# A hybrid retention and S5 encoder layer on eight cores: six of the first sequence's sixteen S5 output groups computed inside the last head round of the third sequence, their result buffer in two other places

## The chip, the cores and the metric

The kernel runs on the 8 NeuronCores of one Trainium2 chip. Each core works alone on three of 24 sequences of 2048 tokens (width 1024); nothing is exchanged. The metric is the device time in microseconds (us) of the slowest core, lower is better.

## The reference, cut to what matters

One layer: RMSNorm, one input projection into a retention group (q, k, v, gate) and an S5 channel group (u), both mixers, a concatenation and one output projection with residual; then RMSNorm, a gated MLP with a centred convolution of width 3, residual, and a last RMSNorm.

```python
def _trunk(x, ...):
    h = _rms_norm(x, norm_mix[i])
    proj = h @ w_in[i]
    q, k, v, g, u = jnp.split(proj, [...], axis=-1)
    ret = _retention(q, k, v, g, ret_gn_gain[i])      # 4 heads of 128, silu(g) * rms(o)
    ssm = _s5(u, ...)                                 # 32 groups of 16 channels, 64 states, both directions,
                                                      # y = gelu(C x + D u), then y * sigmoid(y @ glu_w + glu_b)
    x = x + jnp.concatenate([ret, ssm], axis=-1) @ w_out[i]
    h = _rms_norm(x, norm_ffn[i])
    x = x + _conv_ffn(h, w_up[i], conv_w[i], conv_b[i], w_down[i])
    return _rms_norm(x, norm_final)
```

## The kernel before, in words

Five engine programs run side by side, each in the order written by hand, and meet only in semaphores (a wait names the event, as `v_on[s, h, b4]`: the letter ahead is the engine that signals, p for TensorE (PE), a for ScalarE (ACT), v for VectorE (DVE), g for GpSimd (POOL), l and st for loads and stores). Every program has two passes. The first goes over the sequences s = 0, 1, 2 with norm, projections of v and u, and the retention heads. The second goes over them again with the S5 output (`s5out`), the output projection, and the FFN.

**Heads.** `*_heads(s)` has five rounds hh = 0 to 4 of 20 slots n. In round hh the projections of head hh (slots 0 to 19, four PSUM banks 0 to 3 in turn) lie among the retention steps of head hh - 1 (`pe_ret`, `act_ret`, banks 4 to 7), so round 4 has retention alone. There, slots 0 and 1 transpose keys, 2 to 9 make states and scores, 10 to 17 the eight output chunks c0 to c7 (lines 2008 to 2014), and slots 13, 15, 17 and 19 the mean over the squared output of each block b4 = 0 to 3 (line 2027), whose bank is `mean_bank` (4, and 3 for odd blocks of the last head). After each mean ACT takes Ln and Exp (1099, 1101), DVE scales the block (1626, event `v_on`), POOL multiplies with the gate (823, `g_mixr`). c6 waits for `v_on` of block 0, whose bank 6 it writes again. In slots 11, 13, 15 and 17 ACT squares a block.

**S5 states of sequence 0.** They are scanned by DVE during the passes of sequences 1 and 2, and copied in round 3 and 4 of sequence 2 into `Fs` (`act_fs`, `dve_fs`). SP, whose program issues nearly all DMAs in order, then loads the far table's first half (637), the wide table `WX` (640, after the last reader of `hT`, whose room it takes) and the far table's second half (643, after `a_Fs` 6 and `v_Fs` 7). After these it stores the gated retention rows `mixT` (629, waits for the last `g_mixr`), and loads the GLU weights (647), `wo` (648), and `mixT` again from HBM (651, after its store). POOL clears the edge columns of `Fs` with two memsets (`pool_fz`, 857 and 859), called after all heads.

**S5 output.** `pe_s5out` makes 16 groups Y0 to Y15, each 8 matmuls of 256 columns (2057 to 2060) in bank n % 4, copied to SBUF by ACT (even, 1138) and DVE (odd, 1680) into `YJ`, 16 KB at 128.5 KB. After Y7, Y11, Y15 and at the end, 16 small matmuls transpose a quarter of YJ into banks 4 to 7 (2076), ACT applies gelu (1143). Then GLU (PE 2085, ACT 1150, DVE 1686, POOL 867) and the output projection (2102, DVE 1701). SP waits for Y15 to load four residual x tiles (658) and two FFN weight tiles (676).

Before Y0, PE waits for the tables, for `Fs`, and for `g_fz`:

```python
            tensor.wait_ge(*l_wf[1][s])
            if s == 0:
                tensor.wait_ge(*a_Fs[s, 6])
                tensor.wait_ge(*v_Fs[s, 7])
            else:
                tensor.wait_ge(*a_Fs[s, 7])
            tensor.wait_ge(*g_fz[s, 1])
```

Of the kernel before, what the change touches and what calls it, by code (L numbers as in the profile page):

```python
# [9 lines left out]
BF16 = mybir.dt.bfloat16  # L10
AF = mybir.ActivationFunctionType
# [67 lines left out]

ACROSS_AT = {0: 12, 1: 12, 7: 12, 8: 12}  # L80
CARRY_AT = {2: 6, 3: 8, 4: 8, 5: 6, 9: 7, 10: 7, 11: 7, 12: 7}


def part_order():
# [68 lines left out]
def emit(nc, counts):  # L153
# [42 lines left out]
    with contextlib.ExitStack() as st:  # L196
# [149 lines left out]
        Fs = at(80, 16384, BF16, "p (m j) -> p m j", m=64)  # L346
        WFr = [at(48 + 16 * i, 16384, BF16, "p (g m) -> p g m", g=32) for i in range(2)]
        WX = at(96, 32 * 384 * 2, BF16, "p (g m) -> p g m", g=32)
        YJ = at(128.5, 16384, BF16, "p (t c) -> p t c", t=16)
        yg = at(32, 16384, BF16, "p (k t) -> p k t", k=4)  # L350
        gt = [at(152.5 + 2 * i, 2048, F32) for i in range(4)]
        gluw = at(160.5, 4096, BF16, "p (k n) -> p k n", k=4)
# [101 lines left out]
        def norm_by(a, v, s, t):  # L454
            return a[s, t] if s == 0 or t % 2 == 0 else v[s, t]

        def sd_of(h, b4):
            return sd2 if h == 3 and b4 % 2 else sd1

        def mean_bank(h, b4):  # L460
            return 3 if h == 3 and b4 % 2 else 4

        def sum_q(kk):
            return (kk // 2 + 5) % 8, kk % 2
# [277 lines left out]
        def pool_program(gpsimd):  # L742
            gpsimd.memset(identf, 0.0).then_inc(*c_pool("id0"))
            gpsimd.wait_ge(*c_pool["id0"])
            gpsimd.affine_select(out=identf, in_=identf, pattern=[[-1, 128]], compare_op=ALU.not_equal, fill=1.0, base=0,
                                 channel_multiplier=1).then_inc(*c_pool("identf"))
            gpsimd.iota(out=pidx[:, 0:1], pattern=[[0, 1]], base=0, channel_multiplier=1, allow_small_or_imprecise_dtypes=True).then_inc(*c_pool("pidx"))
            gpsimd.iota(out=ta, pattern=[[1, 2048]], base=0, channel_multiplier=0, allow_small_or_imprecise_dtypes=True).then_inc(*c_pool("lidx"))
            for key, v in cvals.items():
                gpsimd.memset(cst[:, key:key + 1], float(v)).then_inc(*c_pool("cst", key))  # L750
            convert_in(gpsimd, cv_u(0), UNIT_U, 2048, 512)
            gpsimd.memset(onesm, 1.0 / 128.0).then_inc(*c_pool("onesm"))
            gpsimd.iota(out=nd, pattern=[[1, 384]], base=-128, channel_multiplier=-1, allow_small_or_imprecise_dtypes=True).then_inc(*c_pool("nd"))
            gpsimd.iota(out=nidx, pattern=[[1, 256]], base=0, channel_multiplier=0, allow_small_or_imprecise_dtypes=True).then_inc(*c_pool("nidx"))
            for s in range(NSEQ):
                pool_norm(gpsimd, s)
                pool_heads(gpsimd, s)
            pool_fz(gpsimd, 0)
            for s in range(NSEQ):
                pool_glu(gpsimd, s)  # L760
                for i in range(16):
                    rstd(gpsimd, a_ss2[s, i], g_rs2(s, i), 2, i)
                pool_ffn(gpsimd, s)
# [41 lines left out]
        def pool_heads(gpsimd, s):  # L805
            for hh in range(5):
                for n in range(20):
                    if s == 1 and hh < 4 and n in (1, 2, 3, 12, 13, 19):
                        m = hh * 6 + (1, 2, 3, 12, 13, 19).index(n)
                        if m < NCT:  # L810
                            convert_wup(gpsimd, m // 2, m % 2)
                    if s == 2 and hh in (1, 2) and n == 5:
                        gpsimd.dma_start(out=wD[(hh - 1) * 1408:hh * 1408, :], in_=w_down_d[(hh - 1) * 1408:hh * 1408, :]).then_inc(*cv_dn(hh - 2))
                    if hh > 0 and n == 1:
# [214 lines left out]
        def act_heads(scalar, s):  # L1029
            for hh in range(5):  # L1030
                for n in range(20):
# [25 lines left out]
                        scalar.activation(out=qs[pi % 2], in_=pbf(PART["p", hh, pi] % 4), func=AF.Copy).then_inc(*a_qs(s, hh, pi))  # L1057
                    if hh > 0:
                        act_ret(scalar, s, hh - 1, n)
                    if s == NSEQ - 1 and (hh, n) in FS_ACT:  # L1060
                        act_fs(scalar, 0, FS_ACT[hh, n])
                    if s < NSEQ - 1 and hh == 4 and n in ((9, 19) if s == 0 else (9, 10)):
# [42 lines left out]
        def act_fs(scalar, s, m):  # L1105
# [19 lines left out]
            else:  # L1125
                scalar.activation(out=Fs[H1, rows, 0:112], in_=src[H1, :, 111::-1], func=AF.Copy).then_inc(*a_Fs(s, m, 0))
                scalar.activation(out=Fs[H1, rows, 112:127], in_=src[H1, :, 126:111:-1], func=AF.Copy).then_inc(*a_Fs(s, m))

        def act_s5out(scalar, s):
            if s > 0:  # L1130
                scalar.wait_ge(*st_y[14 % 3][s - 1, 14])
                scalar.wait_ge(*v_yo[s - 1, 15])
            for ct in range(5):
                for m in range(4):
                    if ct < 4 and m % 2 == 0:
                        n = ct * 4 + m
                        scalar.wait_ge(*p_y[s, n])
                        scalar.activation(out=YJ[:, :, n * 32:(n + 1) * 32].rearrange("p t (g c) -> p g t c", g=2),
                                          in_=pbf(n % 4).rearrange("p (g t c) -> p g t c", g=2, t=16), func=AF.Copy).then_inc(*a_YJ(s, n))
# [404 lines left out]
        def dve_heads(vector, s):  # L1544
# [3 lines left out]
            for hh in range(5):  # L1548
                for n in range(20):
# [14 lines left out]
                    scan_next(vector, scan_ops(s, hh, n))  # L1564
                    if s < NSEQ - 1 and hh == 4 and n in ((14,) if s == 0 else (14, 16)):
                        dve_hb(vector, s + 1, (n - 14) // 2)
                    if s == NSEQ - 1 and (hh, n) in FS_DVE:
                        dve_fs(vector, FS_DVE[hh, n])
            if s == 0:
# [95 lines left out]
        def dve_fs(vector, m):  # L1665
# [5 lines left out]
            vector.tensor_copy(out=Fs[H1, rows, 0:112], in_=src[:, :, 111::-1]).then_inc(*v_Fs(0, m, 0))  # L1671
            vector.tensor_copy(out=Fs[H1, rows, 112:127], in_=src[:, :, 126:111:-1]).then_inc(*v_Fs(0, m))

        def dve_s5out(vector, s):
# [3 lines left out]
            for n in range(1, 16, 2):  # L1678
                vector.wait_ge(*p_y[s, n])
                vector.tensor_copy(out=YJ[:, :, n * 32:(n + 1) * 32].rearrange("p t (g c) -> p g t c", g=2),  # L1680
                                   in_=pbf(n % 4).rearrange("p (g t c) -> p g t c", g=2, t=16)).then_inc(*v_YJ(s, n))
# [234 lines left out]
        def pe_heads(tensor, s):  # L1916
            tensor.wait_ge(*a_V[s, 14])
            tensor.wait_ge(*v_V[s, 15])
            for hh in range(5):
                for n in range(20):  # L1920
# [7 lines left out]
                        pe_part(tensor, s, "s", hh, (n - 7) // 2)  # L1928
                    if hh > 0:
                        pe_ret(tensor, s, hh - 1, n)  # L1930


        def pe_part(tensor, s, part, h, i):
# [21 lines left out]
        def pe_ret(tensor, s, h, n):  # L1955
# [72 lines left out]

        def pe_s5out(tensor, s):
            if s == 0:  # L2030
                tensor.wait_ge(*v_r["s", NSEQ - 1, 3, 7])
                tensor.wait_ge(*l_ub0["out"])
            else:
                tensor.wait_ge(*l_ub[0][s])
            tensor.wait_ge(*l_wx[s])
            tensor.wait_ge(*l_wf[0][s])
            tensor.wait_ge(*l_wf[1][s])
            if s == 0:
                tensor.wait_ge(*a_Fs[s, 6])
                tensor.wait_ge(*v_Fs[s, 7])  # L2040
            else:
                tensor.wait_ge(*a_Fs[s, 7])
            tensor.wait_ge(*g_fz[s, 1])
            for ct in range(5):
                for m in range(4):
                    if ct == 4:
                        continue
                    n = ct * 4 + m
                    if n == 8 and s > 0:
                        tensor.wait_ge(*l_ub[1][s])  # L2050
                    if n >= 4:
                        tensor.wait_ge(*done_by(a_YJ, v_YJ, n)[s, n - 4])
                    for gg in range(2):
                        g = n * 2 + gg
                        out = pbf(n % 4)[:, gg * 256:(gg + 1) * 256]
                        U_ = Ub if s == 0 else Ubh
                        tensor.matmul(out, lhsT=U_[:, 0, g, :], rhs=WX[:, g, 128:384], start=True, stop=False)
                        tensor.matmul(out, lhsT=U_[:, 1, g, :], rhs=WX[:, g, 0:256], start=False, stop=False)
                        tensor.matmul(out, lhsT=Fs[:, g, :], rhs=WFr[0][:, g, :], start=False, stop=False)
                        inst = tensor.matmul(out, lhsT=Fs[:, 32 + g, :], rhs=WFr[1][:, g, :], start=False, stop=True)  # L2060
                    inst.then_inc(*p_y(s, n))
                if ct > 0:
                    tensor.wait_ge(*a_YJ[s, ct * 4 - 2])
                    tensor.wait_ge(*v_YJ[s, ct * 4 - 1])
                    for th in range(2):
# [7 lines left out]
                        else:  # L2073
                            tensor.wait_ge(*v_on[NSEQ - 1, 3, 3])
                        for t in range(8):
                            inst = tensor.matmul(pbf(4 + th * 2 + t // 4)[:, t % 4 * 128:(t % 4 + 1) * 128], lhsT=YJ[:, th * 8 + t, (ct - 1) * 128:ct * 128], rhs=identn, start=True, stop=True)
# [171 lines left out]
```

## Time and profile before

| what | us |
|---|---|
| three runs of the kernel | 2651.45 (median), 2650.01, 2805.24 |
| the profiled execution, its own time | 2648.06 |
| its span, slowest core (core 2) | 2646.5 |
| spans of the eight cores | 2636.4 to 2646.5 |
| busy on core 2: PE, DVE, ACT, POOL | 2380.0, 1804.9, 1270.0, 896.4 |

The profile is of one execution, and its timelines are of core 2 unless another is named. Times are from the first instruction's start. A timeline row is: start, length, engine, line, operation, out<-in, form, count, and in brackets the idle time before it with what ended it. PE's clock has two levels: a matmul of 512 columns is shown as 0.38 us at the full one and 0.59 to 0.63 at half, one of 256 columns as 0.27 and 0.42; the lengths overlap, the distance between starts is the cost.

### The profile page before, as it was taken

What the parts mean: (1) busy time and instruction counts of PE and PEld (TensorE: products, weight loads), DVE (VectorE), ACT (ScalarE), POOL (GpSimd) and SP (SyncE); (2) the same over time, 40 slices, a digit from 0 to 9 for tenths busy, and PEclk for the clock granted to TensorE, in tenths of its full rate; (3) what the DMA queues carried; (4) which work ended last, traced back from release to release, by engine and by line L of the source; (5) the groups of instructions that cost most, each with busy time, mean ns of one, the idle gap of its engine ahead of it and who ended that gap; (6) DMA issues with size and microseconds to landing.
All of it is one profiled execution on the core that took longest, in us unless ns stands there. A gap on an engine that the chain in (4) does not pass through costs nothing.

```text
span 2646.5 us, 39539 instructions; the slowest of 8 cores (2636.4 to 2646.5 us)
## 1 busy us (share of the span) xinstructions
PE 2380.0 (90%) x12744; PEld 1183.6 (45%) x12744; DVE 1804.9 (68%) x2371; ACT 1270.0 (48%) x1931; POOL 896.4 (34%) x962
## 2 busy tenths in 40 slices
PE   3798769876898699999999999999999999999998
PEld 1444336433554354444444544444444544444443
DVE  7667766777777545886797456976896356745752
ACT  4555554465446655551454355542552545533541
POOL 4207641476236521331232122331331113312330
PEclk9899979998999799999999999999999999999999
DMA  9822046686647384522423774414216765223212
GB/s 207 135 103 68 33 144 163 155 113 97 195 153 99 124 262 172 199 71 89 159 69 136 241 249 157 153 68 163 103 50 215 229 217 183 80 80 112 72 49 96
DMA packets 122375, 361.31 MB, mean 137 GB/s; under 512 B 22640, under 2 KB 52976, under 8 KB 107632
## 3 DMA queue, kind: packets, MB, share of 16 engines
q1 hardware_dynamic: 84336, 333.62, 37.5%
q0 software_dynamic: 37840, 25.17, 8.6%
q8 instruction: 109, 1.79, 0.3%
q14 instruction: 90, 0.74, 0.1%
HBM read 299.53 MB, written 112.71 MB: 156 GB/s over the span
## 4 chain that ended last, share of the span: by engine, by line
PE 74%; DVE 10%; issue 6%; ACT 5%; DMA 4%; POOL 1%; DVEq 0%; SPq 0%; ACTq 0%; POOLq 0%
PE ph L2152 31%; PE ph L2137 17%; PE ph L2102 6%; PE ph L1952 5%; PE ph L1873 3%; PE ph L1842 2%; PE ph L2085 1%; DVE big L1433 1%; DMA big<-x 1%; ACT big L1076 1%; DVE big L1598 1%; DMA big<-wU_s 1%; PE ph L1913 1%; DVE big L1626 1%; DVE big L1617 1%
## 5 line engine op out<-in xcount | busy, mean ns | idle before, releaser
L2152 PE MATMUL ph<-big 128*128 128x512 bf16 x4224 | 919.4, 381 | 15.9 <-DMA big<-wU_s 10.4
L2152 PEld LDWEIGHTS ph<-big 128*128 128x128 bf16 x4224 | 414.2, 98 | 520.0 <-issue 26.7
L2137 PE MATMUL ph<-big 128*128 128x512 bf16 x2112 | 457.0, 379 | 0.2 <-POOL big L884 0.2
L1749 DVE SCALAR_TENSOR_TENSOR big<-ph,big 128x1023 f32<-128x1023 f32 x264 | 338.1, 1281 | 143.2 <-ACT big L1196 85.3
L2137 PEld LDWEIGHTS ph<-big 128*128 128x128 bf16 x2112 | 206.6, 98 | 249.6 <-issue 0.9
L1952 PE MATMUL ph<-big 128*128 128x512 bf16 x1152 | 279.3, 389 | 20.7 <-DVE big L1598 18.3
L875 POOL TENSOR_TENSOR big<-big 128x1023 bf16<-128x1023 f32 x66 | 155.8, 2361 | 338.9 <-ACT big L1171 338.9
L795 POOL TENSOR_SCALAR big<-big 128x1 f32<-128x1 f32 x144 | 53.2, 370 | 624.3 <-ACT big L1178 376.3
L842 POOL TENSOR_TENSOR big<-big 128x512 bf16<-128x512 f32 x96 | 138.8, 1447 | 316.8 <-DVE big L1598 316.6
L1178 ACT ACTIVATE big<-big 128x1024 bf16<-128x1024 f32 x48 | 50.7, 1057 | 351.9 <-DVE big L1732 351.9
L1598 DVE TENSOR_TENSOR big<-ph,big 128x512 f32<-128x512 f32 x192 | 128.5, 683 | 81.8 <-ACT big L1057 66.4
L1732 DVE TENSOR_TENSOR big<-ph,big 128x512 f32<-128x512 f32 x96 | 61.8, 686 | 172.9 <-PE ph L2137 172.9
L1756 DVE SCALAR_TENSOR_TENSOR big<-ph,big 128x1024 f32<-128x1024 f32 x132 | 169.4, 1283 | 13.8
L1753 DVE SCALAR_TENSOR_TENSOR big<-ph,big 128x1023 f32<-128x1023 f32 x132 | 169.3, 1283 | 13.8
L1952 PEld LDWEIGHTS ph<-big 128*128 128x128 bf16 x1152 | 112.0, 100 | 146.5 <-issue 38.9
L2102 PE MATMUL ph<-big 128*128 128x512 bf16 x768 | 172.6, 379 | 3.6 <-DVE big L1686 3.6
L1196 ACT ACTIVATE big<-ph,big 128x1024 f32<-128x1024 f32 x132 | 157.8, 1196 | 0.0
L1202 ACT ACTIVATE big<-ph,big 128x1023 f32<-128x1023 f32 x132 | 157.8, 1196 | 0.0
L1195 ACT ACTIVATE big<-ph,big 128x1 f32<-128x1 f32 x132 | 46.4, 351 | 215.4 <-PE ph L2152 215.4
L1171 ACT ACTIVATE big<-big 128x1023 f32<-128x1023 f32 (+1 forms) x132 | 138.9, 1053 | 19.0 <-DVE big L1756 19.0
L884 POOL TENSOR_TENSOR big<-big 128x896 bf16<-128x896 f32 x66 | 137.6, 2085 | 0.0
L1842 PE MATMUL ph<-big 128*128 128x512 bf16 x384 | 104.9, 423 | 19.0 <-ACT big L975 19.0
(181 smaller groups left out, 3364.0 us busy)
## 6 DMA issues: line engine op xcount, KB each, us to landing
big<-wU_s SPq DMA_DIRECT2D x66, 1024.0 KB, 4.9
big<-x SPq DMA_DIRECT2D x96, 512.0 KB, 6.2
x_s<-big SPq DMA_DIRECT2D x48, 512.0 KB, 3.5
big<-x_s SPq DMA_DIRECT2D x48, 512.0 KB, 3.4
y<-big SPq DMA_DIRECT2D x48, 512.0 KB, 2.6
big<-wD_s SPq DMA_DIRECT2D x3, 5632.0 KB, 25.5
big<-s5far_s SPq DMA_DIRECT2D x6, 2048.0 KB, 10.9
big<-sx_s SPq DMA_DIRECT2D x6, 2048.0 KB, 9.9
```

The costliest lines, as they stand in the source:

```text
L875: gpsimd.tensor_tensor(out=aT[:, c, 0:HALF - 1], in0=A_[:, 1, 0:HALF - 1], in1=A_[:, 0, 0:HALF - 1], op=ALU.mult).then_inc(*g_cp(s, u))
L1196: scalar.activation(out=acc[u % 2][:, vg, 0:HALF], in_=z, func=AF.Identity, scale=cw[:, ch, 1:2], bias=cb[:, ch:ch + 1]).then_inc(*a_z(s, ...
L1202: scalar.activation(out=acc[u % 2][:, vg, 2:HALF + 1], in_=z[:, 1:HALF], func=AF.Identity, scale=cw[:, ch, 1:2], bias=cb[:, ch:ch + 1]).th ...
L1598: vector.tensor_tensor(out=dst, in0=pbf(PART[part, h, pi] % 4), in1=table[:, tb * 512:(tb + 1) * 512], op=ALU.mult).then_inc(*v_r(part, s, ...
L1749: vector.scalar_tensor_tensor(out=A_[:, vg, p + 1:p + 1 + n], in0=z[:, 0:n], scalar=cw[:, ch, 0:1], in1=A_[:, vg, p + 1:p + 1 + n], op0=AL ...
L1753: vector.scalar_tensor_tensor(out=A_[:, vg, 0:n], in0=z[:, 1:HALF], scalar=cw[:, ch, 2:3], in1=A_[:, vg, 0:n], op0=ALU.mult, op1=ALU.add). ...
L1756: vector.scalar_tensor_tensor(out=A_[:, vg, 0:HALF], in0=z, scalar=cw[:, ch, 2:3], in1=A_[:, vg, 0:HALF], op0=ALU.mult, op1=ALU.add).then_ ...
L1842: inst = tensor.matmul(pbf(2 + t % 2), lhsT=hT[:, kt, t * 128:(t + 1) * 128], rhs=wv[:, kt, :], start=kt == 0, stop=kt == 7)
L1952: inst = tensor.matmul(pbf(m % 4), lhsT=w, rhs=hT[:, kt, tb * 512:(tb + 1) * 512], start=kt == 0, stop=kt == 7)
L2102: inst = tensor.matmul(pbf(b * 2 + hf), lhsT=mixT[:, kt, i * 128:(i + 1) * 128], rhs=wo[:, kt, hf * 512:(hf + 1) * 512], start=kt == 0, st ...
L2137: inst = tensor.matmul(pbf(down_bank(i) + hf), lhsT=lhsT, rhs=wdn[:, c, hf * 512:(hf + 1) * 512], start=c == 0, stop=c == NCT - 1)
L2152: inst = tensor.matmul(ph[u % 2 * 2 + vg][:, hf * 512:(hf + 1) * 512], lhsT=wup[n % NWU][:, kt, vg, (c % 2) * 128:(c % 2 + 1) * 128], rhs= ...
```

## The change

1. `pool_fz(gpsimd, 0)` is called in slot 3 of round 4 of the last sequence instead of after all heads.
2. The body of a group Y is a function `pe_y`. For sequence 0, Y0 is issued at the end of slot 15 of round 4 of the last sequence, Y1 of slot 16, Y2 of 17, Y3 of 18, Y4 and Y5 of 19; `pe_s5out(0)` begins with Y6. The waits ahead of Y0 move with it, and Y3 waits for the Ln that reads bank 3.
3. ACT copies YJ 0 at the end of slot 16 and YJ 2 of slot 18; DVE copies YJ 1 of slot 17 and YJ 3 of slot 19. The rest stays in `*_s5out`.
4. The mean product of block 3 of the last head goes to bank 7 instead of 3, in all three sequences, and waits for `v_on` of block 1; that of block 2 waits as before.
5. `YJ` is two buffers of 8 KB, at 120 and 144 KB for sequence 0 and at 128.5 and 136.5 KB for the others.

```diff
+Y_AT = {15: (0,), 16: (1,), 17: (2,), 18: (3,), 19: (4, 5)}
+YJ_AT = {16: (0,), 17: (1,), 18: (2,), 19: (3,)}
...
-        YJ = at(128.5, 16384, BF16, "p (t c) -> p t c", t=16)
+        YJ_of = [[at(kb, 8192, BF16, "p (t c) -> p t c", t=16) for kb in kbs] for kbs in ((120, 144), (128.5, 136.5), (128.5, 136.5))]
...
+        def yj_out(s, n):
+            return YJ_of[s][n // 8][:, :, n % 8 * 32:n % 8 * 32 + 32].rearrange("p t (g c) -> p g t c", g=2)
+
...
         def mean_bank(h, b4):
-            return 3 if h == 3 and b4 % 2 else 4
+            return (4, 3, 4, 7)[b4] if h == 3 else 4
...
                 pool_heads(gpsimd, s)
-            pool_fz(gpsimd, 0)
...
+                    if s == NSEQ - 1 and hh == 4 and n == 3:
+                        pool_fz(gpsimd, 0)
...
                         act_ret(scalar, s, hh - 1, n)
+                    if s == NSEQ - 1 and hh == 4:
+                        for i in YJ_AT.get(n, ()):
+                            if i % 2 == 0:
+                                act_yj(scalar, 0, i)
...
+                    if s == NSEQ - 1 and hh == 4:
+                        for i in YJ_AT.get(n, ()):
+                            if i % 2 == 1:
+                                dve_yj(vector, 0, i)
...
                         pe_ret(tensor, s, hh - 1, n)
+                    if hh == 4 and s == NSEQ - 1:
+                        for i in Y_AT.get(n, ()):
+                            pe_y(tensor, 0, i)
...
-                if h == 3 and b4 >= 2:
-                    tensor.wait_ge(*a_oln[s, h, b4 - 2])
+                if h == 3 and b4 == 2:
+                    tensor.wait_ge(*a_oln[s, h, 0])
+                if h == 3 and b4 == 3:
+                    tensor.wait_ge(*v_on[s, h, 1])
...
+        def pe_y(tensor, s, n):
+            if n == 0:
+                tensor.wait_ge(*(l_ub0["out"] if s == 0 else l_ub[0][s]))
+                tensor.wait_ge(*l_wx[s])
+                tensor.wait_ge(*l_wf[0][s])
+                tensor.wait_ge(*l_wf[1][s])
+                if s == 0:
+                    tensor.wait_ge(*a_Fs[s, 6])
+                    tensor.wait_ge(*v_Fs[s, 7])
+                    tensor.wait_ge(*v_r["s", NSEQ - 1, 3, 7])
+                else:
+                    tensor.wait_ge(*a_Fs[s, 7])
+                tensor.wait_ge(*g_fz[s, 1])
+            if n == 3 and s == 0:
+                tensor.wait_ge(*a_oln[NSEQ - 1, 3, 1])
...
+            if n >= 4:
+                tensor.wait_ge(*done_by(a_YJ, v_YJ, n)[s, n - 4])
+            for gg in range(2):
...
```

## Rows read from the trace of the kernel before

**Rows 1.** The page's part 4, the chain that ended last, by engine

```profile
PE 74%; DVE 10%; issue 6%; ACT 5%; DMA 4%; POOL 1%; DVEq 0%; SPq 0%; ACTq 0%; POOLq 0%
```

**Rows 2.** Windows, core 2: us, busy us (count) by engine, PEclk, DMA share, GB/s

```profile
919.40:924.40 5.00, 0.00 (x0) 0.03 (x1) 1.50 (x2) 1.68 (x3) 3.00 (x4) 0.50 0.07 28
```

**Rows 3.** PE's timeline of core 2: start us, us, line and form, idle before

```profile
913.76 0.38 PE L2027 MATMUL ph<-big 128*128 128x512 bf16 x1
...
916.10 0.58 PE L2008 MATMUL ph<-big 128*128 128x256 bf16 x2 [1.96 <-DVE big L1626]
...
917.54 0.63 PE L2027 MATMUL ph<-big 128*128 128x512 bf16 x1
...
918.75 0.59 PE L2027 MATMUL ph<-big 128*128 128x512 bf16 x1 [0.57 <-ACT big L1087]
...
924.40 0.37 PE L2057 MATMUL ph<-big 128*128 128x256 bf16 x1 [5.07 <-POOL big L859]
...
929.48 0.42 PE L2057 MATMUL ph<-big 128*128 128x256 bf16 x1
...
930.06 0.27 PE L2057 MATMUL ph<-big 128*128 128x256 bf16 x1
...
933.99 1.06 PE L2076 MATMUL ph<-big 128*128 128x128 bf16 x16
```

**Rows 4.** Timelines of POOL, DVE and ACT, core 2

```profile
902.97 1.20 POOL L848 TENSOR_TENSOR big<-big 128x512 bf16<-128x512 bf16 x1
...
919.76 0.69 ACT L1099 ACTIVATE big<-ph,big 128x512 f32<-128x512 f32 x1
...
921.34 0.75 DVE L1626 SCALAR_TENSOR_TENSOR big<-ph,big 128x512 f32<-128x512 f32 x1 [0.63 <-ACT big L1101]
...
922.30 1.15 POOL L823 TENSOR_TENSOR big<-big 128x512 bf16<-128x512 f32 x1 [0.22 <-DVE big L1626]
...
926.36 0.60 ACT L1138 ACTIVATE big<-ph 128x512 bf16<-128x512 f32 x1 [5.20 <-PE ph L2060]
...
928.08 0.69 DVE L1680 CAST big<-ph 128x512 bf16<-128x512 f32 x1 [5.99 <-PE ph L2060]
```

**Rows 5.** Timeline of SP's queue, core 2: the DMA issues

```profile
906.70 0.32 SPq L643 DMA_DIRECT2D big<-s5far_s  x1
...
923.53 0.32 SPq L629 DMA_DIRECT2D mixr_s<-big  x1
...
924.00 0.38 SPq L647 DMA_DIRECT2D big<-wG_s  x1
...
932.72 0.33 SPq L651 DMA_DIRECT2D big<-mixr_s  x1
```

**Rows 6.** DMA issues of core 2 by tensor: count, size, us to landing

```profile
big<-s5far_s SPq DMA_DIRECT2D x1, 2048.0 KB, 7.6
big<-wG_s SPq DMA_DIRECT2D x1, 512.0 KB, 11.1
big<-mixr_s SPq DMA_DIRECT2D x1, 2048.0 KB, 17.2
```

**Rows 7.** The same view of core 3, its second far-table load

```profile
big<-s5far_s SPq DMA_DIRECT2D x1, 2048.0 KB, 10.4
```

**Rows 8.** PE's timeline of core 3, its chunk c6

```profile
916.74 0.38 PE L2008 MATMUL ph<-big 128*128 128x256 bf16 x2 [1.26 <-DVE big L1626]
```

**Rows 9.** The chain of core 2 in order of time, GLU and output projection

```profile
947.53 9.27 PE ph L2085 x36
...
964.03 10.52 PE ph L2102 x48
```

**Rows 10.** Timelines of PE and DVE, core 2, end of sequence 0's heads

```profile
352.11 0.59 PE L2027 MATMUL ph<-big 128*128 128x512 bf16 x1 [0.57 <-ACT big L1087]
...
353.78 0.75 DVE L1626 SCALAR_TENSOR_TENSOR big<-ph,big 128x512 f32<-128x512 f32 x1
...
358.00 0.75 DVE L1626 SCALAR_TENSOR_TENSOR big<-ph,big 128x512 f32<-128x512 f32 x1 [0.24 <-DVE big L1433]
```

More of the change, by code:

```diff
@@ L1127, in act_fs, with act_yj @@
                 scalar.activation(out=Fs[H1, rows, 112:127], in_=src[H1, :, 126:111:-1], func=AF.Copy).then_inc(*a_Fs(s, m))
+        def act_yj(scalar, s, n):
+            scalar.wait_ge(*p_y[s, n])
+            scalar.activation(out=yj_out(s, n), in_=pbf(n % 4).rearrange("p (g t c) -> p g t c", g=2, t=16), func=AF.Copy).then_inc(*a_YJ(s, n))
         def act_s5out(scalar, s):
@@ L1134, in act_s5out @@
                 for m in range(4):
[L1135 to L1139, printed above, removed]
+                    n = ct * 4 + m
+                    if ct < 4 and m % 2 == 0 and (s > 0 or n >= 4):
+                        act_yj(scalar, s, n)
                     if ct > 0 and m >= 2:
@@ L1672, in dve_fs, with dve_yj @@
             vector.tensor_copy(out=Fs[H1, rows, 112:127], in_=src[:, :, 126:111:-1]).then_inc(*v_Fs(0, m))
+        def dve_yj(vector, s, n):
+            vector.wait_ge(*p_y[s, n])
+            vector.tensor_copy(out=yj_out(s, n), in_=pbf(n % 4).rearrange("p (g t c) -> p g t c", g=2, t=16)).then_inc(*v_YJ(s, n))
         def dve_s5out(vector, s):
@@ L1677, in dve_s5out @@
                 vector.wait_ge(*v_yo[s - 1, 15])
[L1678 to L1681, printed above, removed]
+            for n in range(5 if s == 0 else 1, 16, 2):
+                dve_yj(vector, s, n)
             for n in range(0, 16, 2):
@@ L2027, in pe_ret @@
                 tensor.matmul(pbf(mean_bank(h, b4)), lhsT=onesm, rhs=sq[b4 % 2], start=True, stop=True).then_inc(*p_mean(s, h, b4))
-        def pe_s5out(tensor, s):
[L2030 to L2043, printed above, removed]
+        def pe_y(tensor, s, n):
[13 more added lines that the diff above has]
+                tensor.wait_ge(*a_oln[NSEQ - 1, 3, 1])
+            if n == 8 and s > 0:
+                tensor.wait_ge(*l_ub[1][s])
+            if n >= 4:
+                tensor.wait_ge(*done_by(a_YJ, v_YJ, n)[s, n - 4])
+            for gg in range(2):
+                g = n * 2 + gg
+                out = pbf(n % 4)[:, gg * 256:(gg + 1) * 256]
+                U_ = Ub if s == 0 else Ubh
+                tensor.matmul(out, lhsT=U_[:, 0, g, :], rhs=WX[:, g, 128:384], start=True, stop=False)
+                tensor.matmul(out, lhsT=U_[:, 1, g, :], rhs=WX[:, g, 0:256], start=False, stop=False)
+                tensor.matmul(out, lhsT=Fs[:, g, :], rhs=WFr[0][:, g, :], start=False, stop=False)
+                inst = tensor.matmul(out, lhsT=Fs[:, 32 + g, :], rhs=WFr[1][:, g, :], start=False, stop=True)
+            inst.then_inc(*p_y(s, n))
@@ L2044, in pe_s5out @@
+        def pe_s5out(tensor, s):
             for ct in range(5):
                 for m in range(4):
-                    if ct == 4:
-                        continue
                     n = ct * 4 + m
[L2049 to L2060, printed above, removed]
@@ L2061, in pe_s5out @@
-                    inst.then_inc(*p_y(s, n))
+                    if ct < 4 and (s > 0 or n >= 6):
+                        pe_y(tensor, s, n)
                 if ct > 0:
@@ L2075, in pe_s5out @@
                         for t in range(8):
-                            inst = tensor.matmul(pbf(4 + th * 2 + t // 4)[:, t % 4 * 128:(t % 4 + 1) * 128], lhsT=YJ[:, th * 8 + t, (ct - 1) * 128:ct * 128], rhs=identn, start=True, stop=True)
+                            inst = tensor.matmul(pbf(4 + th * 2 + t // 4)[:, t % 4 * 128:(t % 4 + 1) * 128], lhsT=YJ_of[s][(ct - 1) // 2][:, th * 8 + t, (ct - 1) % 2 * 128:(ct - 1) % 2 * 128 + 128], rhs=identn, start=True, stop=True)
                         inst.then_inc(*p_try(s, ct - 1, th))
```

## The prediction

> **What bounds the kernel now.** First the page's chain that ended last: TensorE (PE) holds 74% of it, DVE and ACT 10% and 5% [rows 1]. So a change pays where PE stands idle and the chain runs through other engines. Then the windows around the edited place: between 919.40 and 924.40 us PE is busy for 0.00 of 5.00 us, at half the full clock [rows 2]. Then PE's timeline [rows 3]: the last two output chunks of the third retention head group (c6 at 916.10, c7 right behind it), the last two mean products (917.54, 918.75), and then nothing until the first S5 output matmul at 924.40, released by POOL's second memset. Eight groups (Y0 to Y7, 64 matmuls) run up to the first YJ transpose at 933.99. The wait is a tail of small steps [rows 4]: mean, Ln at 919.76, the DVE scaling at 921.34, POOL's product at 922.30 (1.15 us), two memsets. The memsets need nothing of that tail; they only stand behind it in POOL's program. From 933.99 on the chain goes through transposes, gelu, GLU (947.53) and output projection (964.03) [rows 9], and behind them PE leads to the end. What the first transpose gains, the end gains, unless a transfer takes over.
>
> **The change, part by part.**
>
> *Memsets.* They move to slot 3 of the last round. What they wait for (last hT reader, last scan step) has long passed; POOL finishes its last rotation product at 902.97 + 1.20 = 904.17 [rows 4] and has nothing until 915.9. They end by about 905. Cost: zero; DVE casts and adds run there, and bounds are 0 and one memset's slot, 0.5 us.
>
> *When Y0 can start.* The last thing it needs is then the second far-table load: issued at 906.70 [rows 5], 7.6 us to landing [rows 6], so 914.3. PE has finished the second mean product (913.76) and would idle until 916.10, when DVE frees bank 6. Y0 fits into that gap if it runs at full clock: one group is 8 matmuls; 24 of them took 924.40 to 929.48, so 0.212 us each and 1.69 a group at half the clock; 36 took 930.06 to 933.99, so 0.109 and 0.87 at full [rows 3]. 914.3 + 0.87 = 915.2, or 916.0 at half: hidden both ways on this core.
>
> *What the other groups do to the retention tail.* Y1 now stands ahead of c7, Y2 and Y3 ahead of the last mean product. That tail is what I must follow, since Y7 waits for YJ copy 3, which DVE issues behind the last scaling. Two cases by the clock from 916.10 on.
> (a) Full clock: c6 0.43, Y1 0.87, c7 0.33, mean 0.22, Y2 and Y3 1.74: the last mean product starts at 916.10 + 3.6 = 919.7 instead of 918.75.
> (b) Half clock until about 920 (from the cold start at 924.40 the pitch fell to the full clock's between 929.48 and 930.06 [rows 3], but here PE was busy before 914 too): c6 (four matmuls) 0.85, Y1 1.69, c7 (three) 0.64, mean 0.43 = 919.7, then Y2 and Y3 almost at full, 2.0: 921.7.
> From its start: 0.6 until Ln, 1.6 to the scaling (919.76 to 921.34), 0.75 for it, 0.65 for YJ copy 3 (DVE, 0.69 [rows 4]), 0.05 of signal: 3.6. In (a) add 0.1 because ACT still copies YJ 2 (0.60 [rows 4]); Y7 starts at 923.4 in (a), 925.3 in (b), takes 0.87, and the first transpose starts at 924.2 or 926.1 instead of 933.99. Y4, Y5, Y6 lie inside that wait. Gain: 9.8 or 7.9 us. I take the middle, 9.0, for this core: the mean product at 913.76 took 0.38 us, that at 917.54 0.63 [rows 3], so the clock had risen and fell back in the gap that Y0 now fills in part.
>
> The Trainium skill ("TensorE: Matmul & The Clock Gate", part 1) says that throttled is the default and activity releases it. The rows agree (half after the idle 5 us, full after steady work); taken alone it favours case (a), 0.8 us better than my middle, since Y0 is activity in a gap.
>
> *Other cores.* The far table is not always that early. On core 3 it is issued at 907.35 and takes 10.4 us [rows 7]: 917.8, while its c6 started at 916.74 [rows 8]. Y0 stands ahead of c6, so c6 starts after 917.8 + 0.87 = 918.7: 1.9 us of the gain go. Reading the same two events on the other cores, c6 slips by 0 to 1.9 us, 0.6 on average. The core that ends last before is core 2, with none. I take off 0.5 for the change of the slowest core and for what the clock phase does later: 8.5.
>
> *Evacuations.* Six copies (0.60 on ACT, 0.69 on DVE) move along with their groups; both engines have idle time between their tail steps. Zero; inside the 3.6 above where they are not. The split buffer keeps 16-element runs: same instruction, so zero, with bounds of the same copies' scatter, 0.1 us each way.
>
> *The mean bank.* In all three sequences the fourth mean product goes to bank 7 and waits for DVE's second scaling instead of ACT's Ln. In sequence 0 that scaling is at 353.78 (DVE is busy with table work) and the product was at 352.11 [rows 10]: it slips to 354.6, 2.5 us; in sequence 1, where DVE has scan steps between, by no more, as I read it. Behind it on PE stand the transposes of the next norm, which then wait for x loads or the scaled tile anyway; ACT's Ln had waited for the same scaling already, and slips by the product, 0.5. Low end 0, high end twice 2.5 = 5.0 lost. I take 0: in sequence 0 DVE's next scaling came only at 358.00, behind its own work and over 2 us after its input.
>
> *Transfers.* The moved tail delays mixr's store (923.53 [rows 5]) by 0.5 to 2.0 us, and with it GLU weights, wo and the mixr reload, which are queued behind it on SP. GLU weights: 924.00 + 11.1 = 935.1 before, 936 to 937 after; GLU would start at 947.53 - 9 = 938.5. Just hidden. Reload: 932.72 + 17.2 = 949.9 before [rows 5, 6], 951 to 952 after, needed at 964.03 - 9 = 955. Hidden by 3. The residual x tiles are issued once Y15 is done, so 9 us earlier too, right behind that reload.
>
> **Sum.** 9.0 - 0.5 = 8.5 us less. The profiled execution took 2648.06 us (span 2646.5), so 2639.6 for it; it lies 3.4 us under the median shown, 2651.45, of three runs. On the median's footing: 2651.45 - 8.5 = 2643.0. That is a third of a percent, and a measurement of this kernel tells about 2% from no change, so the verdict expected is "same".
>
> **Rivals.**
>
> 1. *The tail is hurt more.* Every core is like core 3, or the clock stays at half to the end. Then c6 is 1.9 us late, or by the half-clock prices the mean product starts at 916.10 + 3.56 + 3.38 = 923.1, and Y4 to Y7 (6.8) take over as the bound: transpose at 930.3, gain 3.7. For it: cores 1 and 3 have the late table; against it: full clock by 930 even from a cold start. Gain 3 to 6, about 2646.5 us. Chance 0.2.
>
> 2. *The transfers bind, and it is slower.* Once the reload (2 MB), the norm row (0.5), the four x tiles (2) and two up-weight tiles (2) are all in flight 9 us earlier, they may share the engines. At the 17.2 us which the reload took behind the GLU weights and wo (about 4.5 MB with itself), another 4.5 MB at the same rate is up to 17 us more: landing at 951.5 + up to 17 = 968, and output projection starts then instead of 964.03. Its place is PE's wait for mixr ahead of output projection; from 955 it eats the gain, from 964 it decides the sign; at its end the kernel is 4 us slower, 2655.5. For it: the DMA engines are full from 924 on. Against it: the GLU weights, a quarter as large as the store ahead of them, landed at 935.1, after the store (the reload, issued at 932.72, waits for it), so each took its turn. Chance of slower 0.05; of a partial loss that leaves less than 3 us of gain 0.12.
>
> The Trainium skill ("DMA: Bandwidth & Descriptors", "Queues, rings and completion order") has descriptors consumed in ring order, though a later one may finish first. By ring order the reload keeps 951 to 952; the landings above agree.
>
> 3. *More than 10.5 us*: case (a) on all cores and a better clock phase in GLU. Chance 0.05.
>
> That the groups don't run early at all: Y0's waits are all met by 914.3, so no chance worth a number; it would give 2651.
>
> **How the numbers follow.** Forecast (gain 6 to 10.5) 0.58. One median against another moves by 1 to 2 us (2650.01 and 2651.45 are two undisturbed runs). Range: 2637 (10.5, plus 3.5 for a median at the profiled run's level) to 2651 (reaches through rival 1 and most of rival 2's partial loss). The likeliest case's own range is 2640 to 2646. Faster by over 2% would need 53 us, which no case holds: 0.01; slower by over 2% 0.01; within 2% 0.98.
>
> **What would show it.** In the new profile: memsets near 904 to 905 us; a first Y matmul near 914.3 on core 2, near the far table's landing on each core; c6 no later than Y0's end; last mean product at 919.7 to 921.7; first transpose 7.9 to 9.8 earlier than 933.99 and output projection earlier by the same; PE never waiting for mixr, GLU weights or x there. Wrong if Y0 starts later than 916, if c6 slips by over 2 us on most cores, if output projection is released by a DMA, or if the norms of sequences 1 and 2 start later by over 1 us.

## The result and the profile after

Over 20 runs each, the changed kernel stands to the kernel before as 0.9977 [0.9968, 0.9986]: 6.1 us less (3.7 to 8.5), "same" by 2%, with medians of 2645.0 and 2651.2 us. Ratios and medians in this document leave out runs in which the clock of a die was held down (with them the two medians are 2691.08 and 2653.86 us); five of the profiles below have such cores as well (changed_again, memset_alone, first_parts, tail_first and reload_last, slowest cores at 2662 to 2695 us) and are therefore read only from each core's c0 to its output projection. The forecast was 2643.0 in 2637 to 2651.

The profiled execution took 2648.07 us, as long as that of before. Its spans show why:

```profile
core 0: 2634.6 us, clock 0.965
core 1: 2627.8 us, clock 0.965
core 2: 2634.2 us, clock 0.962
...
core 6: 2646.5 us, clock 0.961
```

The slowest core is now core 6, whose c0 (the first output chunk of the last round) started at 918.41 us against 902 to 910 on the others, so it was late before it came to the edited place. The mean span over the eight cores fell from 2640.8 to 2634.5 us. The slowest core of one profile says little about 8 us; so from here on the edited place is read on every core, from its own c0 on.

The page's chain of core 6, by engine, answers to [rows 1]; with another core as the slowest, its shares are no measure of the change:

```profile
PE 71%; DVE 12%; issue 6%; DMA 5%; ACT 5%; POOL 1%; DVEq 0%; SPq 0%; ACTq 0%; POOLq 0%; another core or an unknown queue 0%
```

The window of [rows 2], core 2, has PE busy for 4.34 of 5.00 us, with the granted clock at 1.00, the upper level:

```profile
919.40:924.40 5.00, 4.34 (x41) 3.49 (x40) 3.30 (x6) 3.18 (x6) 2.31 (x2) 1.00 0.01 2
```

PE's timeline of core 2, to be laid beside [rows 3]: L2052 is the mean, L2077 the first matmul of half a group Y, L2031 a chunk, L2103 the YJ transposes.

```profile
912.69 0.38 PE L2052 MATMUL ph<-big 128*128 128x512 bf16 x1
915.08 0.27 PE L2077 MATMUL ph<-big 128*128 128x256 bf16 x1 [2.01 <-DMA big<-s5far_s]
...
915.95 0.38 PE L2031 MATMUL ph<-big 128*128 128x256 bf16 x2
...
917.59 0.38 PE L2052 MATMUL ph<-big 128*128 128x512 bf16 x1
...
919.55 0.38 PE L2052 MATMUL ph<-big 128*128 128x512 bf16 x1
...
921.47 0.27 PE L2077 MATMUL ph<-big 128*128 128x256 bf16 x1 [0.66 <-DVE big L1694]
...
923.25 0.27 PE L2077 MATMUL ph<-big 128*128 128x256 bf16 x1
...
924.12 1.06 PE L2103 MATMUL ph<-big 128*128 128x128 bf16 x16
```

Y0 waits for the far table and for nothing else that the profile shows; it is so on seven of the eight cores. c6 stands right behind it (915.95), all spacings are the full clock's, and the transposes start 8.17 us after c6 where they had started 17.89 after it. The 0.66 us ahead of 921.47 is Y5's wait for DVE's YJ copy 1, issued behind a scaling.

The other engines of core 2 [rows 4]. POOL's memsets are done at 904.0, and its last product still runs from 922.71, with nothing on PE behind it any more:

```profile
903.15 0.37 POOL L865 MEMSET big<- 64x64 bf16 x1
903.64 0.38 POOL L867 MEMSET big<- 64x64 bf16 x1
...
922.71 1.16 POOL L831 TENSOR_TENSOR big<-big 128x512 bf16<-128x512 f32 x1 [0.63 <-DVE big L1644]
```

DVE: a YJ copy, the last scaling, then two YJ copies in a row, the first of which is YJ 3, for which Y7 waits:

```profile
920.64 0.68 DVE L1694 CAST big<-ph 128x512 bf16<-128x512 f32 x1
921.75 0.75 DVE L1644 SCALAR_TENSOR_TENSOR big<-ph,big 128x512 f32<-128x512 f32 x1 [0.44 <-ACT big L1113]
922.42 1.28 DVE L1694 CAST big<-ph 128x512 bf16<-128x512 f32 x2
```

SP's issues and the landings of core 2 [rows 5, 6]; the reload lands at 932.74 + 15.5 = 948.2:

```profile
905.74 0.32 SPq L650 DMA_DIRECT2D big<-s5far_s  x1
...
923.95 0.32 SPq L636 DMA_DIRECT2D mixr_s<-big  x1
924.41 0.38 SPq L654 DMA_DIRECT2D big<-wG_s  x1
...
932.74 0.33 SPq L658 DMA_DIRECT2D big<-mixr_s  x1
```

```profile
big<-s5far_s SPq DMA_DIRECT2D x1, 2048.0 KB, 8.7
big<-wG_s SPq DMA_DIRECT2D x1, 512.0 KB, 10.3
big<-mixr_s SPq DMA_DIRECT2D x1, 2048.0 KB, 15.5
```

On core 7 the far table is late, as it was on core 3 before [rows 7, 8]: issued at 906.97, landed 9.8 us later at 916.8, and Y0 and c6 come behind it:

```profile
917.46 0.27 PE L2077 MATMUL ph<-big 128*128 128x256 bf16 x1 [3.15 <-DMA big<-s5far_s]
```

GLU and output projection in core 2's chain start at 937.66 and 952.83 [rows 9: 947.53 and 964.03], neither behind a transfer:

```profile
937.66 13.12 PE ph L2112 x60
...
952.83 10.52 PE ph L2129 x48
```

End of sequence 0's heads on core 2 [rows 10]: the last two mean products are 4.34 us apart, where they had been 1.21.

```profile
351.75 0.59 PE L2052 MATMUL ph<-big 128*128 128x512 bf16 x1
356.09 0.59 PE L2052 MATMUL ph<-big 128*128 128x512 bf16 x1 [3.76 <-DVE big L1644]
```

### The profile page after: what moved, and what is told of

Same layout as the page of the kernel before. It is cut to its first block, busy times and chain, and to the rows that moved or that the text cites. A ratio compares the mean times of both kernels' runs of the same rounds, so it can differ in the third digit from the quotient of the medians.

```text
span 2646.5 us, 39308 instructions; the slowest of 8 cores (2627.8 to 2646.5 us)
## 1 busy us (share of the span) xinstructions
PE 2364.8 (89%) x12512; PEld 1183.1 (45%) x12744; DVE 1806.5 (68%) x2371; ACT 1270.5 (48%) x1931; POOL 893.1 (34%) x962
## 4 chain that ended last, share of the span: by engine, by line
PE 71%; DVE 12%; issue 6%; DMA 5%; ACT 5%; POOL 1%; DVEq 0%; SPq 0%; ACTq 0%; POOLq 0%; another core or an unknown queue 0%
PE ph L2179 31%; PE ph L2164 17%; PE ph L2129 6%; PE ph L1975 5%; PE ph L1893 2%; PE ph L1862 2%; DVE big L1389 2%; PE ph L2112 2%; DMA big<-wU_s 2%; DMA big<-x 1%; DVE big L1447 1%; ACT big L1088 1%; PE ph L1933 1%; DVE big L1616 1%; DVE big L1644 1%
## 6 DMA issues: line engine op xcount, KB each, us to landing
big<-s5far_s SPq DMA_DIRECT2D x6, 2048.0 KB, 10.5
```

## Experiments

Each kernel differs from the changed one only by the edit shown. Distances are means over the eight cores of its profile; the projection column runs from c0 to the first output projection matmul. The ratio is to the kernel before, measured on the same chip. tail_first and reload_last ran once or twice, which gives no ratio.

| kernel | c0 to c6 | c6 to first transpose | c0 to first transpose (range) | c0 to projection | ratio [95%] |
|---|---|---|---|---|---|
| before | 6.61 | 16.71 | 23.32 (22.5 to 24.6) | 52.55 | 1 |
| changed | 7.58 | 8.17 | 15.76 (14.8 to 16.9) | 44.89 | 0.9977 [0.9968, 0.9986] |
| changed_again | 7.62 | 8.17 | 15.79 (14.8 to 17.3) | 45.06 | 0.9988 [0.9958, 1.0018] |
| memset_alone | 6.64 | 9.92 | 16.57 (16.5 to 16.7) | 45.91 | 0.9975 [0.9956, 0.9995] |
| memset_again | 6.55 | 10.91 | 17.46 (16.6 to 18.8) | 46.80 | 0.9970 [0.9959, 0.9981] |
| bank_and_buffers | 6.66 | 16.82 | 23.48 | 52.93 | 1.0001 [0.9992, 1.0011] |
| copies_first | 7.48 | 7.31 | 14.79 (14.0 to 15.9) | 44.14 | 0.9979 [0.9970, 0.9989] |
| y0_after_c6 | 6.58 | 9.95 | 16.53 (16.0 to 17.6) | 46.26 | 0.9976 [0.9958, 0.9994] |
| tail_first | 7.67 | 7.51 | 15.18 (14.1 to 17.2) | 44.48 | none |
| reload_last | 8.21 | 8.49 | 16.70 (14.4 to 19.5) | 56.19 | none |
| first_parts | 6.59 | 7.29 | 13.88 (13.4 to 14.2) | 43.50 | 0.9943 [0.9901, 0.9985] |
| first_parts_again | 6.62 | 7.24 | 13.86 (13.4 to 14.2) | 44.05 | 0.9962 [0.9946, 0.9978] |

One per mille is 2.65 us. Most of the ratios tell a whole gain from none (that of changed_again does not), but none tells the changed kernel from memset_alone. The distances can, and they carry the comparisons below; what a distance gains at the projection is not yet shown to reach the end of the kernel.

### The memsets alone

```diff
-Y_AT = {15: (0,), 16: (1,), 17: (2,), 18: (3,), 19: (4, 5)}
-YJ_AT = {16: (0,), 17: (1,), 18: (2,), 19: (3,)}
+Y_AT = {}
+YJ_AT = {}
...
-                    if ct < 4 and (s > 0 or n >= 6):
+                    if ct < 4:
```

and the loops of ACT and DVE over YJ from 0 and 1 again: all 16 groups stand after the heads, the memsets stay in slot 3.

> The changed kernel with all sixteen groups back in the S5 output stage (no group and no YJ copy in the last head round); the early memsets, the split buffer and bank 7 stay. It tells how much of the gain is the wait that went and how much the six groups. Measured from the first output chunk c0 to the first YJ transpose, 23.3 us is the mean over the cores before and 15.8 with the whole change. Theory A (the memsets standing behind the tail were most of it): Y0 starts right after the last mean product, 9.6 us after c0, eight groups take 7 to 9 us, so 17 to 18.5 us, and 5 to 6 us less than before in all. Theory B (the groups beside the tail are most of it): the groups meet the tail's copies and the cold clock again, 20 us or more, and at most 3 us less than before.

PE's timeline of core 2 in this kernel, from c6 on:

```profile
918.84 0.38 PE L2031 MATMUL ph<-big 128*128 128x256 bf16 x2 [1.96 <-DVE big L1644]
...
920.90 0.38 PE L2052 MATMUL ph<-big 128*128 128x512 bf16 x1 [0.75 <-ACT big L1099]
...
921.81 0.27 PE L2077 MATMUL ph<-big 128*128 128x256 bf16 x1 [0.54 <-issue]
...
928.80 1.06 PE L2103 MATMUL ph<-big 128*128 128x128 bf16 x16
```

Theory A holds, with a little more than it gave. The edit of two memsets gives 6.75 of the changed kernel's 7.56 us at the first transpose, and 6.6 of 7.7 at the output projection. From the start of the last mean product to Y0 it is 0.90 us instead of 5.59, and the eight groups take 6.98 instead of 9.01: Y0 starts at the upper clock on all eight cores (0.27 us a matmul), where before it started at the lower one on all eight (0.37 [rows 3]).

### Bank and buffers alone

The same, and `pool_fz` back after all heads: what is left is the mean bank and the split YJ.

```diff
+            pool_fz(gpsimd, 0)
...
-                    if s == NSEQ - 1 and hh == 4 and n == 3:
-                        pool_fz(gpsimd, 0)
```

> Only the split YJ buffer and bank 7 for the fourth mean product, with its wait for DVE's scaling; memsets and all groups where they were before. My theory: 0 us, at most 1 either way, and the norms of sequences 1 and 2 start as before. Rival: the later mean product at the end of sequences 0 and 1 costs up to 2.5 us each, so 2 to 5 us slower than before.

The old wait is back (core 1):

```profile
917.74 0.37 PE L2076 MATMUL ph<-big 128*128 128x256 bf16 x1 [5.20 <-POOL big L866]
```

The distance is 23.48 against 23.32 and the ratio 1.0001, so bank and buffers together cost between -2.1 and 2.9 us. The fourth mean product does slip: in sequence 0 from 1.2 to 4.3 us behind the third, in sequence 1 from 1.1 to 3.0, on every core. The traces show where the slip ends. The first transposes of the next norm, right behind that product, come 1.1 and 1.0 us later after c0, which the expectation did not have (11.95 instead of 10.86 us in sequence 0, 10.75 instead of 9.71 in sequence 1, as means of the cores). The second ones wait for DVE before and after, and come when they did: 20.11 against 20.06, and 14.15 against 14.15.

### Copies ahead of the scalings

```diff
-YJ_AT = {16: (0,), 17: (1,), 18: (2,), 19: (3,)}
+YJ_AT = {16: (0, 1), 18: (2, 3)}
```

> The changed kernel with DVE's copies YJ 1 and YJ 3 ahead of the scaling that they stood behind (slots 16 and 18 instead of 17 and 19). If Y5 and Y7 wait for those two copies, as I hold, the first transpose comes 0.8 to 1.0 us earlier: 14.9 us after c0 instead of 15.8, and about 0.8 us less in all. Rival: the last scaling slips by a copy (0.7 us) and the first transpose, which needs it, gains nothing: 15.7 or more.

DVE's timeline of core 4: each copy now stands ahead of the scaling.

```profile
926.77 0.68 DVE L1694 CAST big<-ph 128x512 bf16<-128x512 f32 x1
927.89 0.75 DVE L1644 SCALAR_TENSOR_TENSOR big<-ph,big 128x512 f32<-128x512 f32 x1 [0.44 <-ACT big L1113]
```

PE's timeline of the same core:

```profile
921.21 0.27 PE L2077 MATMUL ph<-big 128*128 128x256 bf16 x1 [1.77 <-DMA big<-s5far_s]
...
922.08 0.38 PE L2031 MATMUL ph<-big 128*128 128x256 bf16 x2
...
925.68 0.38 PE L2052 MATMUL ph<-big 128*128 128x512 bf16 x1
...
929.39 1.06 PE L2103 MATMUL ph<-big 128*128 128x128 bf16 x16
```

As expected, the copies were waited for. From c6 to the transpose 7.31 us are left, 0.86 less; with c6 0.10 earlier it makes 0.97 from c0 on. From 922.08 to 929.39 PE has c6, c7, two mean products and seven groups to do; at the full spacings of the prediction (0.43, 0.33, 0.44 and 7 times 0.87) that is 7.29 us: PE's own work bounds this stretch, and no order of the same work behind c6 can be shorter.

### Y0 behind c6

```diff
-Y_AT = {15: (0,), 16: (1,), 17: (2,), 18: (3,), 19: (4, 5)}
+Y_AT = {16: (0, 1), 17: (2,), 18: (3,), 19: (4, 5)}
```

> The changed kernel with Y0 behind chunk c6 (slot 16, with Y1) instead of ahead of it. c6 no longer waits for the far table: 6.7 us after c0 on every core, instead of 6.7 to 8.7. If Y0 in the idle 2 us ahead of c6 keeps PE's clock at its full level, as I hold, the clock falls there again, c7 and the groups take nearly double for some microseconds, and the first transpose comes 16.5 us or more after c0. Rival: the clock would have stayed without it, and leaving out the wait for the table gains: 15.4 or less.

PE's timeline of core 5, with the gap ahead of c6 empty again:

```profile
920.72 0.38 PE L2052 MATMUL ph<-big 128*128 128x512 bf16 x1
...
923.06 0.38 PE L2031 MATMUL ph<-big 128*128 128x256 bf16 x2 [1.96 <-DVE big L1644]
...
924.27 0.27 PE L2077 MATMUL ph<-big 128*128 128x256 bf16 x1 [0.60 <-issue]
...
926.01 0.38 PE L2031 MATMUL ph<-big 128*128 128x256 bf16 x2
...
932.87 1.06 PE L2103 MATMUL ph<-big 128*128 128x128 bf16 x16
```

c6 comes 6.2 to 6.7 us after c0, as expected, and the first transpose 16.53 us after it, which is the number of the expectation (16.5 or more) but not by its mechanism. The 1.96 us of idle time did not bring the clock down: c6 behind it still shows 0.38 us, and so on seven of eight cores (core 2 fell, 17.57 us). So Y0 in the gap is not what keeps the clock up.

The version is 0.77 us slower than the changed one for another reason. c7 starts 2.95 us after c6 here and 1.31 in the changed kernel, and the last mean product 5.24 instead of 3.60. Of these 1.64 us, 0.87 are the matmuls of Y0. The other 0.77 lie between c6 and Y0, where PE idles for 0.60 us although nothing that the profile shows holds it. memset_alone has such a gap ahead of Y0 too (0.54 us, in its rows above), over 3 us after the table's landing. The program has eight waits ahead of Y0; that they take this time is likely, and no run tests it. Ahead of c6 they lie in idle time, behind it in the path.

### The changed kernel again, and the retention tail first

changed_again is the changed kernel without an edit.

> The changed kernel as it is, beside its variants on the same chip. 15.8 us from chunk c0 to the first YJ transpose and 44.9 to the output projection as a mean of the cores, 6 us less than before in the time of the slowest core.

All distances come within 0.2 us. The ratio, 3.2 us less where 6 were expected, has an interval that holds 1 and 0.9977 both.

```diff
-Y_AT = {15: (0,), 16: (1,), 17: (2,), 18: (3,), 19: (4, 5)}
-YJ_AT = {16: (0,), 17: (1,), 18: (2,), 19: (3,)}
+Y_AT = {15: (0,), 17: (1, 2), 19: (3, 4, 5)}
+YJ_AT = {16: (0, 1), 18: (2, 3)}
```

> Built on copies_first: Y1 behind c7 and its mean product instead of ahead of c7, Y3 behind the last mean product, so that each step of the tail comes up to 0.9 us earlier. Theory A (with the copies out of the way PE's work is the bound): the last mean product comes 0.9 us earlier, the first transpose does not: 14.8 us after c0. Rival (the tail is still the bound): 13.9.

The last mean product comes 2.73 us after c6 instead of 3.60, and the transpose gains nothing: c6 to the transpose takes 7.31 to 7.41 us on seven cores, as in copies_first (7.31). On core 0, where c6 ran at the lower clock although Y0 stood ahead of it, it takes 8.84, which makes the mean 7.51 and its total 17.2. So the tail is not the bound once the copies stand ahead.

### The parts of Y0 to Y2 that need no second table, first

```diff
+                        if n == 15:
+                            pe_y(tensor, 0, 0, "first")
+                            pe_y(tensor, 0, 1, "first")
+                            pe_y(tensor, 0, 2, "first")
+                        if n == 16:
+                            pe_y(tensor, 0, 0, "last")
+                        if n == 17:
+                            pe_y(tensor, 0, 1, "last")
+                            pe_y(tensor, 0, 2, "last")
```

with copies_first's order of the copies; Y3 to Y5 stay in their slots. "first" is the first three matmuls of each group and does not wait for the second far table; "last" is the fourth of `gg` 0 and all of `gg` 1, and waits for it.

> Built on copies_first: the first three of the four products of one half of Y0, Y1 and Y2, which don't need the late far table, are issued in the idle 2 us ahead of c6 (9 matmuls, 1.0 us at full clock), the other 15 of these groups behind c6 and c7; only they wait for the table. Theory A (c6 waits for the table through Y0, and from c6 on PE's own work is the bound): c6 at 6.7 us after c0 on every core, first transpose 55 x 0.109 + 1.2 = 7.2 us later, at 13.9, 0.9 earlier than copies_first and 1.9 earlier than the changed kernel. Rival (from c6 on the tail of mean, Ln, scaling is the bound): the same 14.8 as copies_first.

> first_parts once more. 13.9 us from c0 to the first YJ transpose, 43.5 to the output projection, and 7 to 9 us less than before in the time of the slowest core (its first measurement, with few undisturbed runs, gave 5.7 in a thousand with a wide interval).

PE's timeline of core 3 in the second of them:

```profile
915.89 0.27 PE L2092 MATMUL ph<-big 128*128 128x256 bf16 x1 [0.43 <-issue]
...
917.42 0.38 PE L2040 MATMUL ph<-big 128*128 128x256 bf16 x2 [0.40 <-DVE big L1644]
...
920.91 0.38 PE L2061 MATMUL ph<-big 128*128 128x512 bf16 x1
...
924.62 1.06 PE L2120 MATMUL ph<-big 128*128 128x128 bf16 x16
```

c6 is released by DVE's scaling again and not by the table: c0 to c6 is 6.59 and 6.62 us, as before the change. The first transpose comes at 13.88 and 13.86, with the smallest spread of all versions that move groups. This is the best version by that distance, 1.9 us better than the changed kernel, with ratios of 0.9943 and 0.9962, both intervals below 1. The second was to be 7 to 9 us less than before and is 10 (6 to 14). At the projection 1.4 and 0.8 us of the 1.9 are left: the clock fell in the GLU stage on five and on seven cores, against two of the changed kernel.

### The reload behind the up-weights

```diff
+            if s > 0:
                 sync.dma_start(out=mixT[:, 0:4, :]...
...
+            if s == 0:
+                sync.dma_start(out=mixT[:, 0:4, :]...
```

The second stands behind the up-weight tiles; so for sequence 0 the norm row, four x tiles and two up-weight tiles (4.5 MB) are ahead of the reload.

> The changed kernel with sequence 0's reload of the retention rows issued behind the four x tiles and two weight tiles instead of ahead of them. It takes the cover of that load away, and tells whether loads of one queue take turns. If they do: the x and weight tiles land no later than in the changed kernel (weights 22 us after issue, or earlier by the missing 2 MB), the reload some 6 us behind them, and the output projection starts 10 to 15 us later than in the changed kernel, slower than before by 3 to 8 us. If they share the engines: weight tiles and reload land together. If the loads do not matter: no difference.

Core 2's landings, and its wait ahead of the output projection:

```profile
big<-wU_s SPq DMA_DIRECT2D x2, 1024.0 KB, 14.8
big<-mixr_s SPq DMA_DIRECT2D x1, 2048.0 KB, 21.6
```

```profile
959.27 6.06 PE L2132 MATMUL ph<-big 128*128 128x512 bf16 x20 [11.75 <-DMA big<-mixr_s]
```

The reload, issued at 937.20, lands at 958.8, and the projection starts 11.3 us later after c0 than in the changed kernel, 3.6 later than in the kernel before. So loads of one queue take turns here. The bytes that lie ahead in the queue are paid for: the reload lands 20.4 to 23.8 us after its issue, over the cores. Those behind it, in the changed kernel, were not: there the reload lands 15.6 us after its issue as a mean of the cores, against 15.9 before, though x and up-weights were issued closer behind it (15.5 and 17.2 [rows 6] on core 2).

### The memsets alone, again

memset_again is memset_alone without an edit, beside first_parts_again.

> memset_alone once more, beside first_parts on the same chip. The steps from c0 to the first YJ transpose 16.6 us, to the output projection 46 us; about 5 us less than before in the mean span of the cores, and about 2.5 us more than first_parts. If instead it lies level with first_parts, what the groups in the head round save is given back behind them.

Four cores fell to the lower clock in this profile: cores 1 and 2 before c6 (18.8 us to the transpose), cores 0 and 6 between c6 and Y0 (17.8 and 17.7). The other four stand at 16.6. So the mean is 17.46, not 16.6. It lies 3.6 us above first_parts_again at the transpose and 2.75 at the projection, where 2.5 were expected. It puts the memsets' share at 5.9 us; with memset_alone, 5.9 to 6.8, and 0.8 to 1.7 for the six groups (1.0 to 1.9 at the projection). The ratios of the two, 0.9970 and 0.9962, are not told apart.

## Why the prediction was right, and where it was not

*The path.* Right as far as the output projection: POOL's memsets stood in the way, and what the first transpose gained reached the projection (7.6 us from c0 to the one, 7.7 to the other). The mean span fell by 6.4: c0 itself came 0.35 us later, and the part behind the projection took 0.9 longer. One profile of each kernel does not say whether that is the change or scatter.

*The sum on core 2.* From c0 to the first transpose it went from 24.59 to 15.68 us, a gain of 8.9 where 9.0 was taken, but by two errors that cancel. It was luck. The middle of cases (a) and (b) was the wrong place: the upper clock held throughout, and c6 to the transpose took 8.17 us, case (a)'s 8.1. Against it, "c6 not delayed on this core" failed: the load took 8.7 us instead of 7.6, and 0.64 us passed from its landing to the first matmul (0.68 on average), a term left out. c6 slipped by 0.8 us. And core 2 was the only core whose c6 ran at the lower clock before, so the sum was made for the core with most to gain: the mean over eight is 7.6.

*The clock's reason.* It failed. "Y0 fills the gap" was given for the clock staying up; y0_after_c6 leaves the gap open and the clock stays up on seven cores of eight. The trace of before had already shown it: the same gap ahead of c6 leaves c6 at 0.38 us on seven cores (core 3's is in [rows 8]), and only on core 2 it fell [rows 3]. Nor is Y0 in the gap enough: in tail_first c6 ran at the lower clock on one core, in reload_last on two. What fell on all eight cores before was the level over the idle 5 us ahead of Y0, and the memsets' move ends that. The level here varies by run and core: the same program held the upper one on all eight cores in memset_alone, and in memset_again two cores had fallen at c6 and two more at Y0. The Trainium skill ("TensorE: Matmul & The Clock Gate", part 1) has throttled as the default and activity as what releases it; the 0.50 granted in the idle window of [rows 2] agrees.

*Other cores.* c6 was to slip by 0.6 us on average, and slipped by 0.97. The term left out goes the right way: with 0.65 us added between landing and matmul, the same reckoning gives 1.2. The tail's 3.6 us and the wait for the copies were right: last mean product to first transpose is 4.57 us on core 2 (3.6 + 0.87 + 0.1 predicted), and copies_first takes the wait away.

*What earned it.* The prediction priced the whole and never the parts; it took the gain from Y0's start in the gap. The two memsets alone bring 5.9 to 6.8 of 7.6 us. This is the largest thing that it did not see: the groups are full PE work wherever they stand, and moving them only fills what idle time is left.

*The mean bank.* 2.5 us of slip was foreseen in sequence 0 and 3.2 measured, and 1.9 in sequence 1. Taking 0 was right: the second transposes of the next norm come no later in either sequence, in the changed kernel as in bank_and_buffers. Its own sign of being wrong, a norm over 1 us later, is just met by the first transposes (1.04 and 1.05 us in the changed kernel) and has no effect behind them.

*Transfers.* The reload landed 4.6 us ahead of the projection (948.2 against 952.83), where 3 were predicted. reload_last shows that rival 2's loss (3.6 us slower than before at the projection; 4 were worked out) exists when the bytes are ahead in the queue, not when they are behind it. The Trainium skill ("DMA: Bandwidth & Descriptors", "Queues, rings and completion order") has descriptors consumed in ring order on each DMA engine, which the two runs bear out (21.6 against 15.5 us to landing on core 2).

*Rivals 1 and 3.* Rival 1's mechanism is refuted: the clock was at its upper level and c6 slipped by 0.97 us, not by 1.9 on every core. Its range of 3 to 6 us is not: the measured 6.1 us (3.7 to 8.5) overlaps it. Rival 3's 10.5 us lie above every measure.

*From the projection to the end.* The forecast of 8.5 us for the kernel stands against 7.7 at the projection, 6.4 in the mean span of the two profiles and 6.1 in the time of the slowest core. A run's time is its slowest core's, and c0 alone differs by up to 16 us among the cores of one run; whether that explains the difference was not tested. Averaged over cores and over the runs that the ratios use, spans fell by 4.5 us in changed_again, 6.3 in memset_alone, 7.8 in memset_again and 8.2 in copies_first, each with a standard error of 0.7 to 1.8. So most of the distance reaches the end, and its last 1 or 2 us are not resolved.

## What to carry to other kernels

Before moving the heavy work of a waiting engine, look at what its wait is for: here two tiny memsets only queued behind a tail that they did not need, and moving them alone gave most of the gain. Where early work waits for a transfer and stands ahead of the critical step, split it: the parts that need nothing of the transfer ahead, the rest behind. And take the distance from an event ahead of the edit, on all cores: it resolves tenths of a us, where the run's time resolves some. It does not say what of it reaches the end.

## What the runs showed of the hardware

- Y0 starts 0.63 to 0.69 us after the far table's landing on the seven cores of the changed kernel where it waited for it. In reload_last the output projection starts 0.41 to 0.50 us after the reload's landing, on all eight. Ahead of Y0 part of the time may be its eight waits: PE idles there for 0.54 us also in memset_alone, where the table had landed over 3 us before.
- PE's clock level at a fixed place of a fixed program varies by run and core. GLU to output projection takes 14.95 to 15.2 us on most cores and 16.2 to 16.9 where the clock falls to 0.50 in the first microseconds of the stage (once 18.1, in copies_first). On core 2 that gave 1.3 us beside the change's 8.9; over eight cores nothing (15.62 before and 15.54 after).
- Loads of one queue that are issued behind others land later by the bytes ahead. The up-weights land 21.9 us after issue in the changed kernel, behind the reload, and 15.9 in reload_last, ahead of it; the reload lands after 15.6 us ahead of them and after 22.4 behind them, with the norm row and the x tiles. Each loses 6 to 7 us by its place.
